# Attention probabilities turned undivided, their reciprocal sums applied on the gates, scores and maxima in two halves of keys, and the sample's join spread over three pairs of heads

### What is the reference?

```
s = jnp.einsum('bqhd,bkhd->bhqk', qb, k) * scale
s = s + cq[..., :, None] - ck[:, :, None, :]
s = jnp.where(kpos <= qpos, s, -jnp.inf)
p = jax.nn.softmax(s, axis=-1)
o = jnp.einsum('bhqk,bkhd->bqhd', p.astype(v.dtype), v)
...
y = (o * jax.nn.silu(z)).astype(h.dtype) @ w_out
```

### What does the change do?

- `prompt_turn` waits for the exponential (`act_p`) and turns the probabilities as they are. The multiplication of p_p by the reciprocal is gone.
- DVE still takes the reciprocals (pp_r). PE spreads them over the partitions with two more products behind the values of a pair, `pp_r` repeated over 64 columns times the identity, into columns 256 to 383 of `aux`. `gate` has one more product: first z_t by the spread reciprocals, then z_t by the values.
- The reciprocal of head h waits, from h = 2 on, until the values of the pair before are done, since pp_r has one column for each of two heads.
- The scores are made in halves: from f = 2 on PE makes the first halves of both heads ahead of the pages and the turn of head 2f-1, the second halves behind it. DVE takes a maximum of each half (`half_max`) and joins the two with a minimum of the negated ones (`prompt_max`). First halves have a semaphore of their own, `pe_sf`.
- Of `sample_heads`, two operations move to f = 5 (`sample_join`) and the fold to f = 6 (`sample_fold`); PE turns the result at f = 7 instead of 5.

```diff
@@ -1116,8 +1118,7 @@
                 if b == 1:
                     nc.tensor.matmul(out[:, 512 - P:512], ident_b[:, :], mask_b[:, :], start=False, stop=False)
                 mm = nc.tensor.matmul(out, st_all[:, 2 * f + r, :], ckq[:, c], start=False, stop=True)
-                if b == 1:
-                    mm.then_inc(pe_s, 1)
+                mm.then_inc(pe_s if b else pe_sf, 1)
 
             def head_scores(f, r):
 
@@ -1129,18 +1130,16 @@
                     score_products(f, r, b)
                     score_sums(f, r, b)
 
-            def scores(f):
-
+            def scores(f, b):
 
                 pe.wait_ge(act_p, 2 * f)
-                for b in range(2):
-                    for r in range(2):
-                        score_products(f, r, b)
-                    for r in range(2):
-                        score_sums(f, r, b)
+                for r in range(2):
+                    score_products(f, r, b)
+                for r in range(2):
+                    score_sums(f, r, b)
 
             def prompt_turn(h):
-                pe.wait_ge(dve_pn, h + 1)
+                pe.wait_ge(act_p, h + 1)
                 for half, taken in ((0, act_t), (1, dve_t)):
                     bank = turn_bank(h, half)
                     if 0 < h < NH - 1:
@@ -1168,6 +1167,10 @@
                         c = HD * (2 * f + r)
                         mm = nc.tensor.matmul(aux[HD * r:HD * r + HD, 0:P], v_sb[:, i, c:c + HD], p_t[r][:, i, :],
                                               start=i == 0, stop=i == TT - 1, tile_position=(0, HD * r))
+                pe.wait_ge(dve_l, 2 * f + 2)
+                for r in range(2):
+                    mm = nc.tensor.matmul(aux[HD * r:HD * r + HD, 2 * P:3 * P], pp_r[:, r:r + 1].to_broadcast([P, HD]), ident,
+                                          start=True, stop=True, tile_position=(0, HD * r))
                 mm.then_inc(pe_pvp, 1)
 
             def new_scores():
@@ -1215,16 +1218,18 @@
                 else:
                     prompt_turn(2 * f - 2)
                     if f < KT:
-                        scores(f)
+                        scores(f, 0)
                 for p in pages_beside(f):
                     sample_page(p)
                 if f:
                     prompt_turn(2 * f - 1)
+                if 2 <= f < KT:
+                    scores(f, 1)
                 if f == NEW_AT:
                     new_turn()
                 if f == LAST_PAGES + 1:
                     sample_last()
-                if f == LAST_PAGES + 2:
+                if f == LAST_PAGES + 4:
                     pe.wait_ge(dve_o, 1)
                     nc.tensor.transpose(b7[0:HD, 384:512], o_n[:, :], ident).then_inc(pe_ot, 1)
                 if f:
@@ -1677,16 +1682,21 @@
                 dve.wait_ge(pe_pv, PAGES)
                 V.tensor_copy(o_1[:, :, :].rearrange("p h d -> p (h d)"), b7[:, 0:256]).then_inc(dve_o1, 1)
 
-            def prompt_max(h):
-                dve.wait_ge(pe_s, h + 1)
-                V.tensor_reduce(pp_nm[:, h % 2:h % 2 + 1], ps[:, score_bank(h):score_bank(h) + 2, :].rearrange("p b t -> p (b t)"),
-                                AX, ALU.max, negate=True).then_inc(dve_mx, 1)
+            def half_max(h, b):
+                dve.wait_ge((pe_sf, pe_s)[b], h + 1)
+                V.tensor_reduce(pp_m[:, h % 2, b:b + 1], ps[:, score_bank(h) + b, :], AX, ALU.max, negate=True).then_inc(dve_mp, 1)
+
+            def prompt_max(h, parts):
+
+                half_max(h, 1)
+                dve.wait_ge(dve_mp, parts)
+                V.tensor_tensor(pp_nm[:, h % 2:h % 2 + 1], pp_m[:, h % 2, 0:1], pp_m[:, h % 2, 1:2], ALU.min).then_inc(dve_mx, 1)
 
             def prompt_norm(h):
                 dve.wait_ge(act_p, h + 1)
+                if h >= 2:
+                    dve.wait_ge(pe_pvp, h // 2)
                 V.reciprocal(pp_r[:, h % 2:h % 2 + 1], pp_l[:, h % 2:h % 2 + 1]).then_inc(dve_l, 1)
-                dve.wait_ge(dve_l, h + 1)
-                V.tensor_scalar(p_p[h % 2][:, :], p_p[h % 2][:, :], pp_r[:, h % 2:h % 2 + 1], None, ALU.mult).then_inc(dve_pn, 1)
 
             def prompt_turn_out(h):
                 dve.wait_ge(pe_t, 2 * h + 2)
@@ -1695,6 +1705,8 @@
             def gate(f):
                 dve.wait_ge(pe_pvp, f + 1)
                 dve.wait_ge(act_g, KT)
+                V.tensor_tensor(z_t[:, f, 0:P], z_t[:, f, 0:P], aux[:, 2 * P:3 * P], ALU.mult).then_inc(dve_gn, 1)
+                dve.wait_ge(dve_gn, f + 1)
                 V.tensor_tensor(z_t[:, f, 0:P], z_t[:, f, 0:P], aux[:, 0:P], ALU.mult).then_inc(dve_g, 1)
 
             def gate_low(f):
@@ -1709,10 +1721,16 @@
                 link(V.reciprocal(st_r[:, 0:1], st_r[:, 0:1]))
                 link(V.tensor_scalar(hm_l[:, :], con[:, C_HM:C_HM + 4], st_r[:, 0:1], None, ALU.mult))
                 link(V.tensor_scalar(hm_a[:, :], hm_l[:, :], st_r[:, 1:2], None, ALU.mult))
-                V.tensor_tensor(o_raw[:, :, :], b7[:, 0:256].rearrange("p (h d) -> p h d", d=HD),
-                                hm_l[:, :].unsqueeze(2).to_broadcast([P, 4, HD]), ALU.mult)
+                link(V.tensor_tensor(o_raw[:, :, :], b7[:, 0:256].rearrange("p (h d) -> p h d", d=HD),
+                                     hm_l[:, :].unsqueeze(2).to_broadcast([P, 4, HD]), ALU.mult))
+
+            def sample_join():
+
                 link(V.tensor_tensor(o_1[:, :, :], o_1[:, :, :], hm_a[:, :].unsqueeze(2).to_broadcast([P, 4, HD]), ALU.mult))
                 link(V.tensor_tensor(o_raw[:, :, :], o_raw[:, :, :], o_1[:, :, :], ALU.add))
+
+            def sample_fold():
+
                 V.tensor_reduce(o_n[:, :], o_raw[:, :, :].rearrange("p h d -> p d h"), AX, ALU.add).then_inc(dve_o, 1)
 
             def sample_gate():
@@ -1731,17 +1749,25 @@
                 if f >= 2:
                     gate(f - 2)
                 if f < KT:
-                    prompt_max(2 * f)
+                    half_max(2 * f, 0)
+                if f < 2:
+                    prompt_max(2 * f, 4 * f + 2)
+                elif f < KT:
+                    half_max(2 * f + 1, 0)
                 if f:
                     prompt_turn_out(2 * f - 1)
                 if f == 0:
                     prompt_norm(0)
-                    prompt_max(1)
+                if f < 2:
+                    half_max(2 * f + 1, 0)
+                    prompt_max(2 * f + 1, 4 * f + 4)
+                elif f < KT:
+                    prompt_max(2 * f, 4 * f + 3)
+                    prompt_max(2 * f + 1, 4 * f + 4)
+                if f == 0:
                     new_max()
                     prompt_norm(1)
                     new_sums()
-                elif f < KT:
-                    prompt_max(2 * f + 1)
                 if f >= 2:
                     gate_low(f - 2)
                 if 0 < f < KT:
@@ -1751,6 +1777,10 @@
                     sample_past()
                 if f == LAST_PAGES + 1:
                     sample_heads()
+                if f == LAST_PAGES + 2:
+                    sample_join()
+                if f == LAST_PAGES + 3:
+                    sample_fold()
                 if f == KT:
                     sample_gate()
 
```

More of the change, by code:

```diff
@@ L277, in build @@
         pp_nm, pp_l, pp_r = (place(n, [P, 2]) for n in ("pp_nm", "pp_l", "pp_r"))
+        pp_m = place("pp_m", [P, 2, 2])
         q_n = place("q_n", [P, KT, 32])
@@ L426, in build @@
         act_g = sem("act_g")
-        dve_ck, dve_qs, pe_s, dve_mx, act_p, dve_pn, pe_t, act_t, dve_t, pe_pvp, dve_g, act_yh, dve_yl = (
-            sem(n) for n in ("dve_ck", "dve_qs", "pe_s", "dve_mx", "act_p", "dve_pn", "pe_t", "act_t", "dve_t", "pe_pvp",
+        dve_ck, dve_qs, pe_s, dve_mx, act_p, dve_gn, pe_t, act_t, dve_t, pe_pvp, dve_g, act_yh, dve_yl = (
+            sem(n) for n in ("dve_ck", "dve_qs", "pe_s", "dve_mx", "act_p", "dve_gn", "pe_t", "act_t", "dve_t", "pe_pvp",
                              "dve_g", "act_yh", "dve_yl"))
         dve_l, dve_gs, act_gs, dve_gl = sem("dve_l"), sem("dve_gs"), sem("act_gs"), sem("dve_gl")
+        pe_sf, dve_mp = sem("pe_sf"), sem("dve_mp")
         dve_qb, dve_kt, pe_qk, dve_s, pe_new, dve_nm, act_e, pe_st, act_st, pe_pv, pe_vo, dve_o, pe_ot = (
```

### What did one profiled run look like?

How to read it: one execution, slowest core, us unless ns; L and a number is a source line. 1 busy time by engine, 2 the same in 40 slices (tenths; PEclk the granted TensorE clock), 3 DMA queues, 4 the chain that set the end, 5 groups by cost and what they waited for, 6 DMA issues and landing times.

```text
span 1043.8 us, 16219 instructions; the slowest of 8 cores (1037.7 to 1043.8 us)
## 1 busy us (share of the span) xinstructions
PE 1004.3 (96%) x7258; PEld 950.3 (91%) x7258; DVE 561.6 (54%) x802; ACT 204.5 (20%) x259; POOL 312.5 (30%) x178
## 2 busy tenths in 40 slices
PE   5999999999999999999999999999999999999987
PEld 5999999999999999999999998899889898884556
DVE  6698426473326592335595335756866510015675
ACT  7311110102110102101001104435100020003542
POOL 1412222213113212203121313649444514423211
PEclk9999999999999999999999999999999999999999
DMA  8112021012011102111111112057286725549110
GB/s 249 48 43 69 32 63 59 31 31 71 31 61 54 39 31 64 39 56 46 51 32 61 34 49 65 39 175 227 84 274 211 243 62 181 178 146 241 43 42 21
DMA packets 29023, 93.29 MB, mean 89 GB/s; under 512 B 3413, under 2 KB 5749, under 8 KB 28794
## 3 DMA queue, kind: packets, MB, share of 16 engines
q1 hardware_dynamic: 19482, 58.40, 17.9%
q0 software_dynamic: 9328, 33.84, 10.8%
q10 hardware_dynamic: 144, 0.02, 0.0%
HBM read 90.04 MB, written 2.20 MB: 88 GB/s over the span
## 4 chain that ended last, share of the span: by engine, by line
PE 86%; DVE 9%; DMA 2%; ACT 1%; issue 1%; POOL 1%; SPq 0%; DVEq 0%; POOLq 0%
PE ps L824 64%; PE ps L879 3%; PE ps L839 2%; PE ps L924 2%; PE ps L925 2%; PE ps L926 2%; PE ps L1110 2%; PE ps L988 2%; PE ps L1011 2%; DMA w_raw<-in_weights 2%; DVE pp_nm L1682 1%; PE ps L1153 1%; DVE x L1392 1%; PE ps L1118 1%; DVE hl L1277 1%
## 5 line engine op out<-in xcount | busy, mean ns | idle before, releaser
L567 POOL TENSOR_TENSOR w_lo<-w_raw,w_hi 128x1024 fp32r<-128x1024 f32 (+2 forms) x98 | 227.3, 2329 | 574.3 <-ACT w_hi L656 574.1
L824 PE MATMUL ps<-hl,w_hi 128*128 128x344 f32 (+1 forms) x1824 | 340.1, 322 | 1.4 <-issue 0.7
L824 PEld LDWEIGHTS ps<-hl,w_hi 128*128 128x128 f32 x1824 | 295.1, 188 | 12.1 <-issue 12.0
L824 PE MATMUL ps<-hl,w_lo 128*128 128x344 f32 x912 | 193.2, 320 | 0.4 <-issue 0.4
L656 ACT CAST w_hi<-w_raw 128x1024 fp32r<-128x1024 f32 (+2 forms) x105 | 101.5, 974 | 455.4 <-DMA w_raw<-in_weights 419.3
L824 PEld LDWEIGHTS ps<-hl,w_lo 128*128 128x128 f32 x912 | 152.8, 188 | 0.6 <-issue 0.5
L1392 DVE TENSOR_TENSOR x<-x,ps 128x1032 f32<-128x1032 f32 x64 | 78.4, 1228 | 70.5 <-PE ps L824 66.7
L824 PE MATMUL ps<-y_hi,w_hi 128*128 128x344 f32 x378 | 80.3, 321 | 4.3 <-DVE x L1392 2.8
L824 PE MATMUL ps<-y_lo,w_hi 128*128 128x344 f32 x378 | 79.9, 320 | 0.0
L824 PE MATMUL ps<-y_hi,w_lo 128*128 128x344 f32 x378 | 79.8, 319 | 0.0
L924 PE MATMUL ps<-w_hi,hl 128*128 128x256 f32 (+1 forms) x240 | 68.5, 285 | 0.9 <-POOL w_lo L567 0.6
(11 more groups left out here) (243 smaller groups left out, 1391.9 us busy)
## 6 DMA issues: line engine op xcount, KB each, us to landing
w_raw<-in_weights SPq DMA_DIRECT2D x86, 512.0 KB, 4.1
x<-in_x_t SPq DMA_DIRECT2D x8, 516.0 KB, 11.9
w_raw<-in_weights SPq DMA_DIRECT2D x16, 256.0 KB
s_sb<-decay SPq DMA_DIRECT2D x1, 1024.0 KB, 8.6
w_raw<-in_weights SPq DMA_DIRECT2D x2, 408.0 KB
out_k<-k_all SPq DMA_DIRECT2D x1, 528.0 KB
out_y<-out_g SPq DMA_DIRECT2D x2, 264.0 KB, 2.1
k_raw<-in_cache_k,k_idx POOLq DMA_INDIRECT x32
```

The lines of the kernel that those rows point to most:

```text
L567: nc.gpsimd.tensor_tensor(w_lo[s][:, 0:width], w_raw[s][:, 0:width], w_hi[s][:, 0:width].bitcast(F32), ALU.subtract).then_inc(pool_wl, 1)
L824: mm = nc.tensor.matmul(out, w, a[b], start=first and i == 0, stop=last and i == 2)
```

### What were the times without the change?

| what | value |
|---|---|
| median of 3 runs | 1047.12 us (1047.03 to 1047.83) |
| the profiled execution's own time | 1045.58 us |
| its span, the slowest core (core 1) | 1043.8 us |
| spans of the 8 cores | 1037.7 to 1043.8 us |
| mean granted clock of the cores | 0.995 to 0.999 |
| PE busy | 1004.3 us, 96% of the span |
| DVE, ACT, POOL busy | 561.6, 204.5, 312.5 us |
| chain that ended last | PE 86%, DVE 9%, DMA 2%, others 3% |

### What did the forecast say?

PE was taken as the bound, busy 71.37 of the attention stage's 79.60 us. Summed steps end the values at 1017.21 instead of 1020.61, gaining 3.4: 1042.2 profiled, 1043.7 us as median; range 1042.2 to 1046.4.

### Did it help?

Run time stayed within half a per cent, down by 0.38%.

The changed kernel took 1044.18 us (median of 13 runs, 1040.99 to 1047.35), the kernel before, on the same chips, 1047.83 (13 runs, 1046.40 to 1050.22). The ratio is 0.9962, with a 95% interval of 0.9952 to 0.9972, so by the ratio the change saves 4.0 us (2.9 to 5.0); 3.4 were forecast. The time of a whole run spreads by several us. Most of that lies ahead of the attention stage: in the profiled execution of the change the eight cores begin it at 936.4 to 943.4. So I also use a sharper number, which I call **the stage**: from the start of the first score product to the start of the first output product. Before it is 941.21 to 1020.54 on core 1, 79.33, and 79.31 to 79.33 on all eight cores.

What follows compares the result with a forecast made beforehand.

Steps and rivals of the forecast that it cites:

- The plain step: One turn of TensorE's attention loop without extra work: two head turns, half-scores, values and spreading, 7.76 us on PE.
- the spreading: Two new PE products per pair that spread the reciprocals: 0.25 us a step, with ends 0.12 and 0.49.
- The ring: Even head's second half-scores, half maximum, join, exponential, turn: ready after 3.88 us, before PE comes at 4.00.
- The half maximum: DVE's maximum over 512 elements: 0.685 us, on a line between measured rows; ends 0.60 and 1.22.
- The join: Joining two half maxima on DVE: 0.16 us, upper end 0.30. As heading, the sample's join: 1.0 us lost in step 5.
- The margins: Time to spare before PE needs each head: 0.12 us for the even, 0.04 for the odd; called the main doubt.
- the rival in which the ring binds: The chain from half-scores to turn makes PE wait in steps 4 to 7; time 1044.4 to 1046.6 us, chance 0.27.
- DVE and the rest: DVE loses 16 divisions of 0.75 us and has slack; copies of turned heads hide behind second halves, 1.78.
- the one that let the first operation through: Of two 128x4 DVE operations, at about 5.77 and 6.05 us, only one falls into POOL's run from 5.82 to 8.18.
- With neither operation held: Rival: the sample's division escapes POOL and PE loses nothing in step 5; gain 4.4, time 1042.7 us, chance 0.12.
- The sample's turn and step 8: The sample's transposition adds 0.25 us in step 7; in step 8 values begin 3.30 after the step, previously 2.98.
- The sum: Steps added through the attention stage: last values end at 1017.21 instead of 1020.61, a gain of 3.4 us.

Runs made afterwards that it cites:

- no spread: The changed kernel without the two products that spread the reciprocals and the gate product that uses them; stage 74.16 to 74.22 us.
- the added link: The changed kernel with the join of two maxima done twice, one behind the other, the first for nothing; stage 76.08 to 76.13 us.
- the run without the cast: The changed kernel with ACT's casts of weights in steps 1, 2, 3, 5, 6, 7 instead of 1 to 6; stage 73.97 to 74.00 us.
- cast first: The changed kernel with ACT's weight casts ahead of the exponentials in steps 2 to 6; stage 78.91 to 78.95 us on six cores, 80.46 and 80.52 on two.
- halves only: The kernel before with scores and maxima in halves, division kept, sample's join in one piece; stage 80.18 to 82.10 us, by core.

### Why was the prediction right, and where it missed?

**The plain step.** Forecast 7.76, measured 7.59. Turn 1.02 and 0.96, first halves 1.63 (forecast 1.72), second halves 1.87 (1.78), values to spreading 1.79, spreading to turn 0.32. The last two are 2.11 together, where the forecast had 1.97 + 0.25 = 2.22. The values' 1.97 was right: in *no spread*, where the turn stands right behind them, they take 1.97 to its start without a wait. The mechanism held. The term that was mis-sized is the spreading, taken as 0.25 and measured at 0.14 by this difference, and at 0.11 to 0.18 by the steps.

**The ring.** The half maximum was drawn on a line at 0.685; it took 0.686 (mean of 32). The join was taken as 0.16; it took 0.160. The margins were forecast at 0.12 for the even head and 0.04 for the odd one. By the added link they are at least 0.19 and about 0.12: the odd one was too small mainly because the hand-over from ACT to PE, read as 0.15 at a copy, is 0.05 behind an exponential. No turn of steps 4, 6, 7 and 8 waits for an exponential, so the rival in which the ring binds did not come, by a little over a tenth of a microsecond.

**DVE and the rest.** No copy of a turned head was late in a plain step, as said. In step 5 the prediction did reckon with the shorter cover (1.02 + 1.72 + 0.51), but it did not ask what whole scores would cover there. Whole scores leave a wait of 0.46 there instead of 1.41, and so the halves cost 1.08 against the kernel without halves.

**The join.** Forecast: a wait of 1.0 in step 5, with one of the two 128x4 operations held by POOL; measured 1.41. The step that failed is the one that let the first operation through, since it would begin 0.05 ahead of POOL. In the trace it did begin 0.03 ahead (989.85 and 989.88) and was held all the same, for POOL's whole run, so that the other one came behind it as well: 0.27 more, and a copy that ended 9.67 after the second halves of step 4 began, where 9.3 was forecast. The other 0.1 of the wait is hand-overs. And the step lost more than its wait: 1.62 by the run without the cast, where the sum took a wait of 1.0 as a loss of 1.0. With neither operation held the prediction had a gain of 4.4; the run without the cast has 5.3. The Trainium skill, SBUF — State Buffer, section "SBUF: two separate sides", gives the shared ports to whichever of the two starts first. By the starts in the records DVE should have had them here; the measurement decides, and it says that a record which begins 0.03 ahead is no protection. Leads of 0.23 to 0.26 were, but there the operation had ended when POOL began. The same section's statement on two SBUF inputs, which no row had borne out before, agrees with the 1.74 of the join in *cast first*.

**The sample's turn and step 8.** The transposition in step 7 was taken as 0.25 and made step 7 0.12 longer than step 6. In step 8 values began 3.30 after the turn, as forecast.

**The sum.** The stage fell by 3.7, for 3.4 forecast (3.3 by the table, which ends with the output product's start and not with the values' record): 0.74 in steps 4, 6, 7 and 8 and 0.1 before them above the forecast, less 0.46 in step 5. In step 5 itself the loss was 0.62 larger and the plain work 0.17 smaller than forecast. The forecast lay so near because misses of opposite sign met; that part is luck. The median of 1044.18 stands for a forecast of 1043.7; the kernel before had a median of 1047.83 beside it, not 1047.12.

What stays open: why PE's clock fell on some cores and not on others after equal waits, and how long it stayed low, from which the 80.81 to 82.10 of *halves only* come. No run sets either.

### What carries over to other kernels?

When an engine's order is rearranged, price the cover at the step with the latest partner, not only at the plain one: the same halves were worth 1.81 with that step freed, 0.27 with it held, and less than nothing beside the division. A short operation on DVE (here a multiplication of 128x4, a join of two numbers, a `gate_low`) can be held until a POOL instruction ends, so look for what starts POOL (here ACT's casts) and move that, to a place where nothing short on the critical chain runs; and look there again, since a moved cast held another operation. An idle stretch of PE of 2 to 3 us can cost up to twice what it lasts: in the three runs with waits of 1.94 to 3.06 the clock fell on 13 of 24 cores, and that cost 0.6 to 2.8 on top.

### What did the hardware show that I had not expected?

- A DVE operation of 0.23 took 2.42 though its record begins 0.03 before POOL's (on all eight cores 0.03 to 0.04), and a join of two numbers for each partition took 1.74 instead of 0.16.
- After PE had idled 2.82 us the granted clock was 0.50 (1.2 GHz) in the next 4 us on core 2 and 1.00 (2.4 GHz) on core 1, in one execution. It fell on 2 of 8 cores with a wait of 1.94, on 5 with 2.82 and on 6 with 3.03 to 3.06. With the wait of 1.41 no core showed less than 1.00 in that stretch.
- The two spreading products, in halves of 64 columns behind like ones, cost 0.11 to 0.18 a step, though their record shows 0.39.
